# Mixture of experts in three-pass fp32: row tables in DRAM instead of gather and scatter products, and a seven-slot weight ring

### Which function is being tuned?

```python
def swiglu(y, wg, wu, wd):
    return (jax.nn.silu(y @ wg) * (y @ wu)) @ wd

def moe(y, w_router, b_router, wg, wu, wd):
    logits = (y @ w_router).astype(jnp.float32) + b_router.astype(jnp.float32)
    top_v, top_i = lax.top_k(logits, TOP_K_EXPERTS)
    gates = jax.nn.softmax(top_v, axis=-1)
    combine = jnp.sum(jax.nn.one_hot(top_i, N_EXPERTS, dtype=jnp.float32) * gates[..., None], axis=-2)
    out = jnp.zeros_like(y)
    for e in range(N_EXPERTS):
        out = out + combine[..., e:e + 1].astype(y.dtype) * swiglu(y, wg[e], wu[e], wd[e])
    return out
```

### What does the change do?

Rows of the tokens are written once, by indirect DMA, to a table in DRAM (`x_rows`), at the place that expert and rank give. The first expert still gathers by a product; each later one reads its 128 rows by a plain DMA and transposes them on TensorE. Each expert but the last writes its output rows to a second table (`out_rows`); in the middle of the last expert the two rows of every token are fetched by indirect DMA and added with their shares, and the last expert is scattered by a product as before. The tables are cleared in the dense stage. The ring has seven raw slots, the low half is written over the raw one, and the high halves have seven quarter slots; a load waits until TensorE has used the unit seven earlier. U and G of odd chunks lie in other banks, hidden transposes have their own bank, and those of the last chunk stand after the second quarter of D5. In the dense layer the two token tiles alternate within a quarter.

```diff
@@ -55,9 +55,12 @@
 UNITS.append(("D", N_CH - 1))
 N_UNITS = len(UNITS)
 AT = {u: n for n, u in enumerate(UNITS)}
-RING = 3
+RING = 7
 QUARTERS = 4
-assert N_UNITS % RING == 0
+HI_RING = 7
+AHEAD = 2
+PREFETCH = 3
...
-    ring_raw = region(RING * UNIT_B)
-    ring_split = region(2 * RING * UNIT_B)
+    QUARTER = UNIT // QUARTERS
+    arena, arena_n = region(9 * UNIT_B), 9 * UNIT_B
+    ring_raw, ring_hi = arena, arena + RING * UNIT_B
     raw = [place(f"raw{s}", (P, UNIT), offset=ring_raw + s * UNIT_B) for s in range(RING)]
-    w_hi = [place(f"w_hi{s}", (P, UNIT), F32R, offset=ring_split + 2 * s * UNIT_B) for s in range(RING)]
-    w_lo = [place(f"w_lo{s}", (P, UNIT), F32R, offset=ring_split + (2 * s + 1) * UNIT_B) for s in range(RING)]
-    arena, arena_n = ring_raw, 3 * RING * UNIT_B
+    w_lo = [place(f"w_lo{s}", (P, UNIT), F32R, offset=ring_raw + s * UNIT_B) for s in range(RING)]
+    w_hi = [place(f"w_hi{s}", (P, QUARTER), F32R, offset=ring_hi + s * QUARTER * 4) for s in range(HI_RING)]
+    rows_in = place("rows_in", (P, D), offset=ring_hi + HI_RING * QUARTER * 4)
...
+    N_SLOTS = N_EXP * P
+    ZERO_ROW = (N_EXP - 1) * P
+    x_rows = nc.dram_tensor("x_rows", [2 * N_SLOTS, D], F32)
+    out_rows = nc.dram_tensor("out_rows", [N_SLOTS, D], F32)
...
+    class Ring:
...
                 if n >= RING:
-                    e.wait_ge(sem["split_lo"].sem, sem["split_lo"].at(split_lo_at(i, n - RING)))
-                    e.sem_inc(sem["load_due"].sem, 1)
+                    e.wait_ge(self.used.sem, self.used.at(self.through(i, n - RING)))
+                    e.sem_inc(sig("load_due").sem, 1)
...
+        def hi_slot(self, n, q):
+            return w_hi[(n * QUARTERS + q) % HI_RING]
+        def split_hi(self, e, i, n, q):
+            if q == 0:
+                s = self.landed[n % RING]
+                e.wait_ge(s.sem, s.at(i * (16 * N_UNITS // RING) + 16 * (n // RING + 1)))
+            if n * QUARTERS + q >= HI_RING:
+                e.wait_ge(self.used.sem, self.used.at(self.through(i, n, q) - HI_RING))
+            c = slice(q * QUARTER, (q + 1) * QUARTER)
+            e.copy(self.hi_slot(n, q)[:, :], raw[n % RING][:, c]).then_inc(self.hi_made.sem, 1)
+        def split_lo(self, e, i, n, q):
+            c = slice(q * QUARTER, (q + 1) * QUARTER)
+            e.wait_ge(self.hi_made.sem, self.hi_made.at(self.through(i, n, q)))
+            e.tensor_tensor(w_lo[n % RING][:, c], raw[n % RING][:, c], self.hi_slot(n, q)[:, :].bitcast(F32),
+                            ALU.subtract).then_inc(self.lo_made.sem, 1)
...
+        def product(self, e, i, n, targets, between={}):
+            kind, c = UNITS[n]
             for q in range(QUARTERS):
...
+                e.wait_ge(self.lo_made.sem, self.lo_made.at(self.through(i, n, q)))
+                wh, wl = self.hi_slot(n, q), w_lo[n % RING]
+                for m in range(2):
+                    k = 2 * q + m
+                    hi_cols, lo_cols = slice(m * 512, (m + 1) * 512), slice(k * 512, (k + 1) * 512)
+                    for bank, hi, lo in targets:
                         if kind == "D":
...
+                            ins = three_passes(e, ps[:, bank + m, :], hi[:, q, :], lo[:, q, :], wh[:, hi_cols], wl[:, lo_cols],
+                                               c == 0 and q == 0, c == LAST_CHUNK and q == QUARTERS - 1)
                         else:
...
+                            ins = three_passes(e, ps[:, bank, :], hi[:, k, :], lo[:, k, :], wh[:, hi_cols], wl[:, lo_cols],
+                                               k == 0, k == KD - 1)
+                ins.then_inc(self.used.sem, 1)
+                if q in between:
+                    between[q]()
...
+            @block.gpsimd
+            def _(e):
+                e.memset(slot_out[:, :], 0.0).then_inc(sig("zeros").sem, 1)
+                e.wait_ge(sig("zeros").sem, sig("zeros").at(1))
+                for b in range(4):
+                    e.dma_start(x_rows[b * 512:(b + 1) * 512, :].rearrange("(n p) d -> p n d", p=P),
+                                slot_out[:, :].unsqueeze(1).to_broadcast([P, 4, D])).then_inc(sig("rows_cleared").sem, 16)
+                e.dma_start(out_rows[ZERO_ROW:ZERO_ROW + P, :], slot_out[:, :]).then_inc(sig("rows_cleared").sem, 16)
+                e.wait_ge(sig("rows_cleared").sem, sig("rows_cleared").at(16 * 5))
...
+    U_BANK, G_BANK, Z_BANK, T_BANK, BACK_BANK, X_BANK = (0, 1), (2, 3), 4, 6, 7, (1, 3)
...
+        def gpsimd(self, e):
...
             else:
...
+                for j in range(2):
+                    for t in range(T):
+                        e.indirect_dma_start(x_rows[:, :], bass.IndirectOffsetOnAxis(slot_of[:, t, j:j + 1], 0), y[:, t, :],
+                                             None).then_inc(sig("rows_out").sem, 16)
+                e.wait_ge(sig("rows_out").sem, sig("rows_out").at(64))
+            e.nop().then_inc(self.s["slot_free"].sem, 1)
+            with e.Fori(0, N_EXP - 1) as i:
+                self.wait(e, "x_T", 2 * i + 2)
+                e.dma_start(rows_in[:, :], x_rows[bass.ds(base + P + i * P, P), :]).then_inc(self.s["x_loaded"].sem, 16)
+                self.wait(e, "acc_out", i + 2)
+                e.dma_start(out_rows[bass.ds(i * P, P), :], slot_out[:, :]).then_inc(self.s["out_written"].sem, 16)
+                self.wait(e, "out_written", 16 * i + 16)
+                e.nop().then_inc(self.s["slot_free"].sem, 1)
...
+            for j, rows in enumerate((rows_0, rows_1)):
+                for t in range(T):
+                    e.indirect_dma_start(rows[:, t, :], None, out_rows[:, :],
+                                         bass.IndirectOffsetOnAxis(row_of[:, t, j:j + 1], 0)).then_inc(self.s["rows_back"].sem, 16)
...
+        def input_hi(self, e, i):
+            for b in range(2):
+                self.wait(e, "x_T", 2 * i + b + 1)
+                e.copy(x_hi[:, 4 * b:4 * b + 4, 0:P], ps[:, X_BANK[b], :].rearrange("p (k s) -> p k s", k=4)).then_inc(self.s["x_hi"].sem, 1)
+        def leave(self, e, i):
+            e.wait_ge(self.ring.used.sem, self.ring.used.at(self.ring.through(i, N_UNITS - 1)))
+            self.wait(e, "slot_free", i + 1)
+            e.copy(slot_out[:, :].rearrange("p (n c) -> p n c", n=2), ps[:, Z_BANK:Z_BANK + 2, :]).then_inc(self.s["acc_out"].sem, 1)
+        def add_rows(self, e):
+            link = linker(e, "more_step" if self.again else "dve_step")
+            self.wait(e, "rows_back", 64)
+            for j, rows in enumerate((rows_0, rows_1)):
+                for t in range(T):
+                    link(e.scalar_tensor_tensor(out=h[:, t, :], in0=rows[:, t, :], scalar=share[:, t, j:j + 1], in1=h[:, t, :],
+                                                op0=ALU.mult, op1=ALU.add))
+            link.end()
...
+        def vector(self, e):
+            def turn(i, last):
+                for n in range(AHEAD, N_UNITS + AHEAD):
+                    for q in range(QUARTERS):
+                        if n < N_UNITS or not last:
+                            self.ring.split_lo(e, i, n, q)
+                        if q == 0 and n == N_UNITS:
+                            self.hiddenT_lo(e, i, LAST_CHUNK)
+                        if q == QUARTERS - 2:
+                            if n in hidden_after:
+                                self.hidden(e, i, hidden_after[n])
+                            if n in transposed_after and n != N_UNITS:
+                                self.hiddenT_lo(e, i, transposed_after[n])
+                            if n == N_UNITS and not last:
+                                self.input_lo(e, i + 1)
+                            if n == AHEAD and last:
+                                for t in range(T):
+                                    e.tensor_scalar(back[:, t, :], iota[:, :], rank[:, t, N_EXP:N_EXP + 1], gate[:, t, N_EXP:N_EXP + 1],
+                                                    ALU.is_equal, ALU.mult).then_inc(self.s["back"].sem, 1)
+                            if n == N_UNITS // 2 and last:
+                                self.add_rows(e)
...
+        def input_T(self, e, i):
+            self.wait(e, "x_loaded", 16 * i + self.earlier)
+            for b in range(2):
+                for k in range(4):
+                    ins = e.transpose(ps[:, X_BANK[b], k * P:(k + 1) * P], rows_in[:, (4 * b + k) * P:(4 * b + k + 1) * P], ident[:, :])
+                ins.then_inc(self.s["x_T"].sem, 1)
+        def gather_first(self, e):
+            self.wait(e, "pick", T)
+            for b in range(2):
+                for k in range(4):
+                    for t in range(T):
+                        ins = e.matmul(ps[:, X_BANK[b], k * P:(k + 1) * P], y[:, t, (4 * b + k) * P:(4 * b + k + 1) * P], pick[:, t, :],
+                                       start=(t == 0), stop=(t == T - 1))
+                ins.then_inc(self.s["x_T"].sem, 1)
+        def tensor(self, e):
+            def turn(i, last):
+                self.wait(e, "x_lo", 2 * i + 2)
```

(242 more changed lines are left out.)

299 lines of the change are left out of this document (128 added, 171 removed).

### What does the profiler show before the change?

One profiled execution on the slowest core, in us unless ns is written; L12 is line 12 of the kernel. 1 busy time (PEld: TensorE's weight loads), 2 busy tenths in 40 slices (PEclk: granted clock), 3 DMA queues, 4 the chain that ended last, 5 costly groups with the idle time before them and its releaser, 6 DMA issues. The chain is left out here.

```text
span 1619.3 us, 20206 instructions
## 1 busy us (share of the span) xinstructions
PE 1499.3 (93%) x7347; PEld 1256.1 (78%) x7347; DVE 1199.8 (74%) x1333; ACT 1002.8 (62%) x1244; POOL 18.2 (1%) x18
## 2 busy tenths in 40 slices
PE   6988799999774799999999999999999999999978
PEld 5987678888674688878878878878878878887857
DVE  4696544545346789889889889888978988988945
ACT  5664433433343567867767767677767776776745
POOL 0000000000003000000000000000000000000000
PEclk9999899999986799999999999999999999999998
DMA  6640665555024599989989989989989989999950
GB/s 189 205 130 27 246 221 177 187 201 177 19 78 157 186 339 368 347 309 365 344 324 373 340 309 370 366 300 362 364 317 345 369 314 331 372 343 329 373 205 27
DMA packets 201605, 433.53 MB, mean 268 GB/s; under 512 B 9180, under 2 KB 38988, under 8 KB 201424
## 3 DMA queue, kind: packets, MB, share of 16 engines
q1 hardware_dynamic: 201552, 432.82, 74.4%
HBM read 430.19 MB, written 2.62 MB: 267 GB/s over the span
## 5 line engine op out<-in xcount | busy, mean ns | idle before, releaser
L1307 DVE TENSOR_TENSOR w_lo<-raw,w_hi 128x1024 fp32r<-128x1024 f32 x756 | 878.1, 1224 | 86.6 <-ACT w_hi L1301 84.8
L1301 ACT CAST w_hi<-raw 128x1024 fp32r<-128x1024 f32 x756 | 736.0, 1049 | 90.8 <-PE ps L358 78.8
L356 PE MATMUL ps<-w_hi,x_hi 128*128 128x512 f32 x1120 | 450.9, 403 | 26.9 <-DVE hidT_lo L1362 18.4
L358 PE MATMUL ps<-w_hi,x_lo 128*128 128x512 f32 x1120 | 441.1, 394 | 0.0
L357 PE MATMUL ps<-w_lo,x_hi 128*128 128x512 f32 x1120 | 441.0, 394 | 0.0
L356 PEld LDWEIGHTS ps<-w_hi,x_hi 128*128 128x128 f32 x1120 | 213.2, 190 | 74.5 <-DVE w_lo L1307 21.8
L358 PEld LDWEIGHTS ps<-w_hi,x_lo 128*128 128x128 f32 x1120 | 213.2, 190 | 45.9
L357 PEld LDWEIGHTS ps<-w_lo,x_hi 128*128 128x128 f32 x1120 | 213.8, 191 | 44.6 <-issue 1.9
L356 PE MATMUL ps<-w_hi,hidT_hi 128*128 128x512 f32 x560 | 218.8, 391 | 3.0 <-DVE hidT_lo L1362 3.0
L358 PE MATMUL ps<-w_hi,hidT_lo 128*128 128x512 f32 x560 | 218.2, 390 | 0.0
L357 PE MATMUL ps<-w_lo,hidT_hi 128*128 128x512 f32 x560 | 217.9, 389 | 0.0
(11 more groups left out here) (279 smaller groups left out, 1259.6 us busy)
## 6 DMA issues: line engine op xcount, KB each, us to landing
raw<-in_w_up_m SPq DMA_DIRECT2D x56, 2048.0 KB, 9.9
raw<-in_w_gate_m SPq DMA_DIRECT2D x56, 2048.0 KB, 9.6
raw<-in_w_down_m SPq DMA_DIRECT2D x56, 2048.0 KB, 8.9
raw<-in_w_up_d SPq DMA_DIRECT2D x7, 2048.0 KB, 8.2
raw<-in_w_gate_d SPq DMA_DIRECT2D x7, 2048.0 KB, 9.1
raw<-in_w_down_d SPq DMA_DIRECT2D x7, 2048.0 KB, 7.9
mix_raw<-in_w_in_e SPq DMA_DIRECT2D x12, 1024.0 KB, 7.7
ple_raw<-in_w_ple_gate SPq DMA_DIRECT2D x8, 1024.0 KB, 7.5
```

What stands on the lines that cost most here:

```text
L356: e.matmul(dst, xh, wh, start=first, stop=False)
L358: return e.matmul(dst, xl, wh, start=False, stop=last)
L1301: e.copy(w_hi[slot(n)][:, c], raw[slot(n)][:, c]).then_inc(sem["split_hi"].sem, 1)
L1307: e.tensor_tensor(w_lo[slot(n)][:, c], raw[slot(n)][:, c], w_hi[slot(n)][:, c].bitcast(F32), ALU.subtract).then_inc(sem["split_lo"].sem, 1)
```

### How long did it take before?

| what | value |
|---|---|
| measured time, median of 3 (lowest to highest) | 1620.38 us (1618.26 to 1621.46) |
| span of the profiled execution | 1619.3 us |
| busy: PE, DVE, ACT | 1499.3, 1199.8, 1002.8 us |
| read from HBM, mean rate over the span | 430.19 MB, 267 GB/s |
| first and last copy to slot_out (before expert 1, after expert 8) | start at 540.4 and 1567.1 us |
| 743 to 866 us (expert stage): PE, DVE, ACT busy | 120.84, 107.35, 90.75 us of 123 |
| the same stretch: DMA share, rate | 0.94, 345 GB/s |
| 170 to 400 us (dense SwiGLU): PE busy, DMA rate | 216.48 of 230 us, 210 GB/s |

### Did it help?

Change in run time: -3.7%.

The changed kernel takes 1559.41 us (median of 4 runs, 1557.98 to 1560.96), the kernel before 1620.45 us in the same comparison: a ratio of 0.9626, with a 95% interval of [0.9609, 0.9643], and 61.0 us less.

What follows compares the result with a forecast made beforehand. The prediction took TensorE to bound the expert stage, with the DMA close behind. 59 + 16 - 8 = 67 us less gave 1553 us; 4 us for the near tie and 3 us for the router chain made 1560 us, range 1544 to 1586.

Steps and rivals of the forecast that it cites:

- Gather and scatter products: Expert stage: 7 gathers of 3.8 us, 8 scatters of 3.6 us and 8 x 0.4 us of transposes leave TensorE, 59 us less.
- A wait of 16 us for the low halves of the transposed hidden chunk: Expert stage, ahead of the last down unit: TensorE's wait for hidT_lo, 16.1 us in eight times, should go.
- Transposes that come: Expert stage: eight 128-wide transposes for each later expert are added on TensorE, 1.2 us each expert, 8 us in seven.
- The DMA as a near tie: Expert stage: DMA at 368 GB/s needs 955 us with the last products, against 959 us for TensorE; 4 us added.
- The dense layer unchanged: Dense layer: stays as it is, since clearing the table falls where the DMA has room; no time added.
- 3 us for the longer router chain: After the router: the longer chain of small operations was expected to add 3 us.
- The way to a slower kernel: Expert stage: 56 SiLU and transpose turns each wait 1.3 us for a split, 73 us back, about 1626 us; slower: 0.05.

### Why was the prediction right in sum, and wrong in four of its terms?

The time was forecast at 1560 us and measured at 1559.4 us. The main cause of the gain is what the forecast named: TensorE bounds the expert stage (120.8 of 123 us busy), and nearly everything taken off it there shortened the kernel. With products of the gather's and the scatter's size put back into seven experts of the changed kernel, it took 1609.56 instead of 1559.41 us: 50.2 us, of the 61.0 us in all. The next largest part is a wait of TensorE once per expert, worth 24.7 us. But four terms missed, and that the sum came out within 1 us is luck: their errors cancelled.

- **Gather and scatter products, 59 us with the small transposes of the way back.** Right: by the run above, 50.2 us for seven of each, and the rest, one more scatter and eight pairs of transposes, is 3.6 + 3.2 us by their durations before.
- **A wait of 16 us for the low halves of the transposed hidden chunk, which was to go because the last transposes now stand earlier.** The wait went, but the step was wrong in place and size. There are nine such waits, 18.2 us, since the window read for the forecast begins behind the first expert's. In all eight experts one stood at the second gate unit, whose PSUM bank held the first chunk's transposes (16.8 us); only the ninth, 1.4 us, stood ahead of the last down unit. A bank of their own for the transposes is enough to take the eight away: in the kernel before with that alone the time fell by 24.7 us. Behind five of the eight waits the granted clock fell, to 0.57 to 0.67 in a stretch of 4 us, and products stood 0.43 instead of 0.23 us apart; behind three it stayed at 1.00. These stretches, 8.6 us by the trace, were missing from the sum.
- **Transposes that come, 8 us.** Measured 1.05 us per expert, 7 us in seven; waits of 4.2 us ahead of the hidden transposes were not in the sum. For the expert stage, as an estimate: 50.2 + 24.7 + 1.4 + 6.8 - 7 - 4.2 = 71.9 us, against 71.8 us in the traces and 67 us forecast. The terms come from times that spread by some 3 us, so that it meets so closely is chance.
- **The DMA as a near tie, with 368 GB/s as what it can do; 4 us added.** Wrong: that rate was what TensorE asked for. It was read where TensorE was busy for 40.50 of 40.50 us. The changed kernel asks for 21 units of 2.10 MB and 1.05 MB of rows in 119.1 us, which is 379 GB/s, and gets it for 119 us at a time; slices of it reach 395, TensorE waits for no weight, and the loads wait for TensorE to free a slot (751.5 of 850 us). A DMA share of 1.02 is thus no sign that the DMA sets the pace. With the loads held back to a ring of five slots the kernel took 1559.66 us, so the depth beyond five is worth nothing; less than five wasn't tried. By the Trainium skill, "DMA: Bandwidth & Descriptors", section "Where 436 GB/s comes from", the ports end at 435 GB/s. The trace agrees in so far as it stays below that: 418 GB/s from 190 to 220 us is the highest mean over 30 us read here.
- **The dense layer unchanged, since the clearing falls where the DMA has room.** Wrong by 11.6 us. The room, 210 GB/s in the mean of the stage, is not there at its start: from 185 to 205 us the kernel before moves 381 GB/s at a share of 1.04. With the 8.9 MB of clearing held back to the tenth unit the kernel took 1553.99 us, 5.4 us less (4.0 us by the ratios, 6.2 us in the dense layer of the traces). About as much, 5.4 us in the traces, is left. It goes with the new order of the streams in the dense layer: the SiLU table is loaded late (1.28 us), TensorE waits for 13.1 us there against 9.7 us before, and the clock falls behind the waits. This part was read from traces, and no run shows its cause.
- **3 us for the longer router chain.** The cost didn't show. The twelve small operations did come, 2.4 us of them, but VectorE had stood idle there for 2.2 us before, until TensorE's sequencer released it, and now for 0.6 us, and 0.6 us of `back` are gone: from the last router operation that both kernels have to the start of the gather it is 3.4 us before and 3.7 us after. From the gather to the first product, where a clear of PSUM and a copy are gone, it is 8.6 and 7.9 us. In all, from the dense layer's end to the first expert product it is 110.0 us before and 109.3 us after.
- **The way to a slower kernel, stalls because the high halves lie only seven quarters ahead.** It didn't happen: TensorE waits for no split in the expert stage, with VectorE busy for 110.2 of 119 us.

So the kernel gained 5 us more than forecast in the expert stage and was spared 4 and 3 us of costs that didn't come, and it lost 12 us in the dense layer that weren't forecast: these cancel, and 0.6 us is left.

### What carries over to other kernels?

Read from its own row at which operand a wait stands before saying what will remove it, and price it with the low clock that may follow it: 16.8 us of waits were worth 24.7 us here. Check that the window of the reading holds every case. A rate seen while another engine sets the pace is demand and not capacity. Spare bandwidth of a stage has to be looked up at the moment when the new transfer starts; here a bulk clear was cheaper behind the stage's first loads than beside them.

### What did the runs show of the hardware?

- Of eight waits of TensorE (seven of 2.16 us, one of 1.69 us), one per expert and with the same work around them, five were followed by 4 us at a granted clock of 0.57 to 0.67, and three, the shortest among them, left it at 1.00. In the changed kernel the transposes' waits, 4.2 us in nine, left it at 1.00 too.
- One core read and wrote 411 GB/s in the mean of 185 to 232 us, 418 GB/s from 190 to 220 us, and up to 395 GB/s in slices of the expert stage.
- Software-issued writes from SBUF to DRAM and hardware-issued loads, while both had work, moved almost the same number of packets (1922 and 1934 in 30 us) but 7.68 and 4.84 MB, since the packets of the writes were larger. A 2 MB load landed after 32.1 instead of 14.8 us.
